# A gated linear attention layer on eight cores: a prefix that begins block by block

### What is the reference?

```python
hn = rmsnorm(x, norm_mix_g)
proj = hn @ w_in
q, k, v, r, a_low = split(proj)
log_a = log_sigmoid(a_low @ w_a2 + b_a) / 16
lc = cumsum(chunks(log_a), axis=2)               # chunks of 64 tokens
lend = lc[:, :, -1:]
g_chunk = exp(lend[:, :, 0])
d_state = einsum('bcshd,bcshv->bchdv', k * exp(lend - lc), v)
s_next = g_chunk[..., None] * s + d_state        # over the chunks
...
o = o + einsum('bclhd,bchdv->bclhv', q * exp(lc), s_prev)
h = x + (rmsnorm(o, norm_g) * silu(r)) @ w_out
out = rmsnorm(h + swiglu(rmsnorm(h, norm_ffn_g)), final_norm_g)
```

### What was edited?

- The transposed tokens and the key weights of the first pair come interleaved by block in one tensor, `first_blocks`, in five transfers of 1, 1, 2, 2 and 2 blocks.
- ScalarE and VectorE split tokens and weights one block at a time, and TensorE makes the low-rank product and the keys of a block as it comes.
- The first pair's squares are taken from its token rows, as for the other pairs; GpSimd's and TensorE's sums go. The first rows are loaded ahead of the second pair's transposed tokens.
- The second pair's keys go to banks 6 and 7, the first pair's outer products to banks 3 and 4. So the second keys no longer wait for the first decayed keys; the third keys wait until the first outer products are copied out of theirs.
- TensorE's order: the second low-rank product and gates move, the third low-rank product stands among the first outer products, the third gates after them. The orders of ScalarE and VectorE are rewritten to fit. 16 products instead of 12 warm TensorE at the start.

```diff
 RING = 8
-WARMING = 12
+WARMING = 16
+FIRST = ((0, 1), (1, 2), (2, 4), (4, 6), (6, 8))
...
         xT_hi = [sb(f"xT_hi{n}", XT + 16 * KB * n, [P, KD, OWN], F32R) for n in range(2)]
         xT_raw = [sb(f"xT_raw{n}", XT + 16 * KB * n + 8 * KB, [P, KD, OWN]) for n in range(2)]
-        xT_first_raw = sb("xT_first_raw", RINGS + 16 * KB, [P, KD, OWN])
...
+        def block_of(k):
+            return next(n for n, (first, end) in enumerate(FIRST) if first <= k < end)
+        def banks_k(p):
+            return BANKS_G if p == 1 else BANKS_K
+        def banks_g(p):
+            return BANKS_K if p == 0 else BANKS_G
...
-                    for part, loaded in ((slice(0, KD // 2), xT_first), (slice(KD // 2, KD), xT_loaded[0])):
-                        sp.dma_start(xT_raw_of(p)[:, part, :], xT[0, :, part, :]).then_inc(loaded, 16)
+                if p == 1:
+                    for part, loaded in ((slice(0, KD // 2), xT_half), (slice(KD // 2, KD), xT_loaded[1])):
+                        sp.dma_start(xT_raw[1][:, part, :], xT[0, :, part, :]).then_inc(loaded, 16)
                     return
-                sp.dma_start(xT_raw_of(p)[:, :, :], xT[p]).then_inc(xT_loaded[p % 2], 16)
+                sp.dma_start(xT_raw[p % 2][:, :, :], xT[p - 1]).then_inc(xT_loaded[p % 2], 16)
...
             sp.dma_start(first_in[:, :], first_small).then_inc(first_loaded, 16)
-            load_xT(0)
-            load_keys(0)
+            for n, (k, end) in enumerate(FIRST):
+                sp.dma_start(first_raw[:, k:end, :], first_blocks[:, k:end, :]).then_inc(block_loaded[n], 16)
             sp.dma_start(wa2_raw[:, :], w_a2).then_inc(wa2_loaded, 16)
-            load_keys(2)
-            load_keys(4)
+            load_x(0)
             sp.dma_start(b_gate[:, :], gate_bias).then_inc(bias_loaded, 16)
-            load_keys(6)
+            load_xT(1)
             sp.dma_start(const_in[:, :], const_small).then_inc(const_loaded, 16)
-            load_xT(1)
             load_x(1)
-            load_x(0)
...
-            def low_rank_high(p):
-                if p == 0:
+            def first_rank(k):
+                if k == 0:
                     pe.wait_ge(wa_ready, 2)
-                else:
-                    pe.wait_ge(aT_done, p)
+                pe.wait_ge(first_lo, k + 1)
+                pe.matmul(ps[0:6 * RANK, BANK_A, 0:OWN], wa_for_hi[:, k, :], xT_hi[0][:, k, :], start=k == 0, stop=False)
+                ins = pe.matmul(ps[0:6 * RANK, BANK_A, 0:OWN], wa_for_lo[:, k, :], xT_lo[0][:, k, :], start=False,
+                                stop=k == KD - 1)
+                if k == KD - 1:
+                    ins.then_inc(a_done, 1)
+            def low_rank(p):
+                pe.wait_ge(aT_done, p)
                 for k in range(KD):
                     if k % 4 == 0:
-                        pe.wait_ge(xT_hi_done, 2 * p + k // 4 + 1)
+                        pe.wait_ge(xT_hi_done, 2 * (p - 1) + k // 4 + 1)
                     pe.matmul(ps[0:6 * RANK, BANK_A, 0:OWN], wa_for_hi[:, k, :], xT_hi[p % 2][:, k, :], start=k == 0,
                               stop=False)
-            def low_rank_low(p):
                 for k in range(KD):
                     if k % 2 == 0:
-                        pe.wait_ge(xT_lo_done, 4 * p + k // 2 + 1)
+                        pe.wait_ge(xT_lo_done, 4 * (p - 1) + k // 2 + 1)
                     ins = pe.matmul(ps[0:6 * RANK, BANK_A, 0:OWN], wa_for_lo[:, k, :], xT_lo[p % 2][:, k, :], start=False,
                                     stop=k == KD - 1)
                 ins.then_inc(a_done, 1)
-            def low_rank(p):
-                low_rank_high(p)
-                low_rank_low(p)
             def gates(p):
                 pe.wait_ge(aT_done, p + 1)
...
-            def first_sums():
-                pe.wait_ge(squares_added, 3)
-                for i in range(NT):
-                    for k in range(2):
-                        ins = pe.matmul(ps[:, BANK_R, 2 * i:2 * i + 2], xT_squares[:, k, tok(i)], ones[:, 0:2].bitcast(F32),
-                                        start=k == 0, stop=k == 1)
-                ins.then_inc(first_summed, 1)
             def key_rows(p, i, k):
-                return three(ps[:, BANKS_K[i], :], xT_hi[p % 2][:, k, tok(i)], xT_lo[p % 2][:, k, tok(i)],
+                return three(ps[:, banks_k(p)[i], :], xT_hi[p % 2][:, k, tok(i)], xT_lo[p % 2][:, k, tok(i)],
                              wk_hi[:, k, :], wk_lo[:, k, :], k == 0, k == KD - 1)
...
-                pe.wait_ge(key_done, 2 * (p - 1) + i + 1)
+                if p > 1:
+                    pe.wait_ge(key_done, 2 * (p - 1) + i + 1)
+                if p == 2:
+                    pe.wait_ge(g_added, KD - NT + i + 1)
...
-                if n >= 2:
+                if c >= 2 or p > 1:
                     pe.wait_ge(g_added, n - 1)
+                elif p == 1:
+                    pe.wait_ge(g_added, KD)
                 for i in range(NT):
-                    ins = three(ps[:, BANKS_G[c % 2], :], x_hi[p % 2][:, i, tok(c)], x_lo[p % 2][:, i, tok(c)],
+                    ins = three(ps[:, banks_g(p)[c % 2], :], x_hi[p % 2][:, i, tok(c)], x_lo[p % 2][:, i, tok(c)],
...
             pe.wait_ge(ones_ready, 1)
             for n in range(WARMING):
                 pe.matmul(ps[:, BANKS_G[1], :], ones[:, 0:P], ones, start=True, stop=True)
-            low_rank(0)
-            for k in range(KD):
+            first_rank(0)
+            first_keys(0)
+            first_rank(1)
+            for k in range(1, KD):
+                if k + 1 < KD:
+                    first_rank(k + 1)
                 first_keys(k)
-                if k == 1:
-                    gates(0)
-                if k == 2:
-                    first_sums()
-            low_rank_high(1)
+            gates(0)
+            low_rank(1)
+            keys(1, 0, 0, 6)
             decays(0, 0)
-            low_rank_low(1)
-            keys(1, 0, 0, 2)
-            gates(1)
-            keys(1, 0, 2, 4)
+            keys(1, 0, 6)
+            keys(1, 1, 0, 2)
             decays_passed(0, 0)
             decays(0, 1)
-            keys(1, 0, 4)
-            keys(1, 1, 0, 2)
+            keys(1, 1, 2, 5)
+            gates(1)
+            keys(1, 1, 5)
             decays_passed(0, 1)
-            keys(1, 1, 2)
-            for p in range(1, PAIRS):
-                if p == 1:
-                    decays(p, 0)
-                    low_rank(p + 1)
-                else:
-                    keys(p, 0, 0, 4)
-                    decays(p, 0)
-                    keys(p, 0, 4)
+            for c in range(KD):
+                if c == 4:
+                    low_rank(2)
+                if c == 6:
+                    decays(1, 0)
+                outer(0, c)
+            decays_passed(1, 0)
+            decays(1, 1)
+            gates(2)
+            for p in range(2, PAIRS):
+                keys(p, 0, 0, 1)
+                if p == 2:
+                    decays_passed(1, 1)
+                keys(p, 0, 1, 4 if p > 2 else 7)
+                decays(p, 0)
+                keys(p, 0, 4 if p > 2 else 7)
                 decays_passed(p, 0)
                 decays(p, 1)
-                if p > 1:
-                    low_rank(p + 1)
-                    keys(p, 1)
-                    if p < PAIRS - 1:
-                        decays_passed(p, 1)
-                if p > 1:
-                    gates(p + 1)
+                low_rank(p + 1)
+                keys(p, 1)
+                if p < PAIRS - 1:
+                    decays_passed(p, 1)
+                gates(p + 1)
                 for c in range(KD):
                     outer(p - 1, c)
-                    if p == 1 and c == 0:
-                        decays_passed(p, 1)
-                        gates(p + 1)
...
                     act.wait_ge(k_done, 2 * (p - 1))
                 k = slice(4 * n, 4 * n + 4)
-                if p == 0 and n == 0:
-                    act.wait_ge(xT_first, 16)
+                if p == 1 and n == 0:
+                    act.wait_ge(xT_half, 16)
                 else:
-                    act.wait_ge(xT_loaded[p % 2], 16 * (p // 2 + 1))
-                hi(xT_hi[p % 2][:, k, :], xT_raw_of(p)[:, k, :]).then_inc(xT_hi_done, 1)
-            def first_squares(n):
-                act.activation(xT_squares[:, 4 * n:4 * n + 4, :], xT_first_raw[:, 4 * n:4 * n + 4, :], ACT.Square)\
-                    .then_inc(xT_squared, 1)
+                    act.wait_ge(xT_loaded[p % 2], 16 * ((p - 1) // 2 + 1))
+                hi(xT_hi[p % 2][:, k, :], xT_raw[p % 2][:, k, :]).then_inc(xT_hi_done, 1)
+            def first_blocks_hi(k):
+                act.wait_ge(block_loaded[block_of(k)], 16)
+                hi(xT_hi[0][:, k, :], xT_first_raw[:, k, :]).then_inc(first_hi, 1)
+                act.activation(wk_hi[:, k, :], wk_raw[:, k, :], ACT.Copy, scale=gain[:, 0, k:k + 1])\
+                    .then_inc(wk_hi_done, 1)
...
                     n = 2 * p + i
```

(227 more changed lines are left out.)

### What did one profiled run look like?

One profiled execution on the slowest core, in us unless ns is written; L12 is line 12 of the kernel. 1 busy time (PEld: TensorE's weight loads), 2 busy tenths in 40 slices (PEclk: granted clock), 3 DMA queues, 4 the chain that ended last, 5 costly groups with the idle time before them and its releaser, 6 DMA issues.

```text
span 519.6 us, 6346 instructions; the slowest of 8 cores (515.6 to 519.6 us)
## 1 busy us (share of the span) xinstructions
PE 504.4 (97%) x2380; PEld 419.6 (81%) x2380; DVE 326.1 (63%) x543; ACT 277.7 (53%) x460; POOL 26.9 (5%) x27
## 2 busy tenths in 40 slices
PE   6899999999999999999999999999999999999994
PEld 4678788888888888788888888888888888888884
DVE  3769858484847575684455476767665666654644
ACT  3569845454555434263355664766555655554642
POOL 1301101010102010000000000000000000000001
PEclk8799999999999999999999999999999999999998
DMA  7931304040404005054344267676666666666652
GB/s 188 348 132 66 139 0 163 0 163 1 163 1 173 0 1 161 2 161 120 105 138 124 81 182 208 169 198 176 186 188 188 188 181 188 181 188 195 192 153 82
DMA packets 32926, 71.08 MB, mean 137 GB/s; under 512 B 3488, under 2 KB 3744, under 8 KB 32000
## 3 DMA queue, kind: packets, MB, share of 16 engines
q1 hardware_dynamic: 32752, 70.41, 45.3%
q10 hardware_dynamic: 144, 0.26, 0.1%
HBM read 69.61 MB, written 1.05 MB: 136 GB/s over the span
## 4 chain that ended last, share of the span: by engine, by line
PE 90%; DVE 4%; DMA 3%; ACT 2%; issue 1%; SPq 0%; DVEq 0%; ACTq 0%
PE ps L522 16%; PE ps L523 16%; PE ps L526 16%; PE ps L355 11%; PE ps L357 11%; PE ps L356 11%; DMA wk_raw<-w_qk 2%; PE ps L368 1%; PE ps L425 1%; PE ps L424 1%; PE ps L375 1%; PE ps L655 1%; DMA ring_raw<-w_qk 1%; ACT ring_hi L792 1%; PE ps L543 1%; PE ps L605 1%
## 5 line engine op out<-in xcount | busy, mean ns | idle before, releaser
L1179 DVE SCALAR_TENSOR_TENSOR ring_lo<-ring_raw,first_in,ring_hi 128x512 fp32r<-128x512 f32 x144 | 100.8, 748 | 29.9 <-ACT ring_hi L792 29.4
L792 ACT ACTIVATE ring_hi<-ring_raw,first_in 128x512 fp32r<-128x512 f32 x144 | 96.4, 720 | 35.1 <-DMA ring_raw<-w_gu 11.5
L522 PE MATMUL ps<-ring_hi,hT_hi 128*128 128x512 f32 x176 | 69.6, 396 | 0.0
L523 PE MATMUL ps<-ring_hi,hT_lo 128*128 128x512 f32 x176 | 68.6, 390 | 0.0
L526 PE MATMUL ps<-ring_lo,hT_hi 128*128 128x512 f32 x176 | 54.3, 390 | 0.0
L355 PE MATMUL ps<-wk_hi,xT_hi 128*128 128x512 f32 x128 | 51.6, 403 | 1.0 <-DVE key L1158 0.6
L357 PE MATMUL ps<-wk_hi,xT_lo 128*128 128x512 f32 x128 | 51.0, 398 | 0.0
L356 PE MATMUL ps<-wk_lo,xT_hi 128*128 128x512 f32 x128 | 51.0, 398 | 0.0
L355 PE MATMUL ps<-key_hi,x_hi 128*128 128x512 f32 x112 | 44.5, 397 | 0.5 <-DVE GT L1169 0.2
L356 PE MATMUL ps<-key_lo,x_hi 128*128 128x512 f32 x112 | 43.7, 391 | 0.0
L357 PE MATMUL ps<-key_hi,x_lo 128*128 128x512 f32 x112 | 43.7, 390 | 0.0
(11 more groups left out here) (196 smaller groups left out, 915.0 us busy)
## 6 DMA issues: line engine op xcount, KB each, us to landing
ring_raw<-w_gu SPq DMA_DIRECT2D x88, 256.0 KB, 3.6
ring_raw<-w_down SPq DMA_DIRECT2D x44, 256.0 KB, 3.1
x_stage<-x SPq DMA_DIRECT2D x8, 1024.0 KB, 8.2
ring_raw<-w_vr SPq DMA_DIRECT2D x32, 256.0 KB, 2.8
xT_raw<-xT SPq DMA_DIRECT2D x7, 1024.0 KB, 6.0
ring_raw<-w_out SPq DMA_DIRECT2D x16, 256.0 KB, 3.1
wk_raw<-w_qk SPq DMA_DIRECT2D x4, 512.0 KB, 9.8
ring_raw<-w_qk SPq DMA_DIRECT2D x8, 256.0 KB, 5.5
```

Source lines behind the costliest of these rows:

```text
L522: pe.matmul(ps[:, banks[t], :], l_hi[:, k, tok(t)], w_hi, start=first, stop=False)
L523: pe.matmul(ps[:, banks[t], :], l_lo[:, k, tok(t)], w_hi, start=False, stop=False)
L792: act.activation(ring_hi[u % RING][:, :], ring_raw[u % RING][:, :], ACT.Copy, scale=by)\
L1179: dve.scalar_tensor_tensor(out=ring_lo[slot][:, :], in0=ring_raw[slot][:, :], scalar=by, in1=ring_hi[slot][:, :].bitcast(F32), op0=ALU.mul ...
```

### How fast was the old version?

| what | value |
|---|---|
| device time, median of 3 | 541.86 us (541.4 to 542.45) |
| profiled execution, span of the slowest core (core 4) | 519.6 us |
| spans of the 8 cores | 515.6 to 519.6 us |
| PE busy | 504.4 us (97%), 2380 matmuls |
| VectorE (DVE) busy | 326.1 us (63%) |
| ScalarE (ACT) busy | 277.7 us (53%) |
| granted TensorE clock, mean of core 4 | 0.986 |

### What was predicted before the run?

TensorE was taken as the bound, fed in the prefix through DMA, ScalarE and VectorE. A gain of 7 us less 9 of waits gave -2, with half a chance of 2 us more from low clock: 543.8 us, range 538.5 to 547.5.

### What happened to the run time?

Slower: a run takes 1.6% more time than it did.

| | device time | ratio to before, 95% interval |
|---|---|---|
| before | 541.86 us | |
| changed | 551.95 us | 1.0162 (1.0129 to 1.0195) |
| the same pair on another chip | before 521.78 us, changed 531.6 to 531.7 us | 1.0182 (1.0158 to 1.0207) |

The change makes the kernel slower by 1.6 to 1.8%. In the executions behind the 551.95 us TensorE was granted a mean clock of about 0.93 on all cores. The clock beside the 541.86 us of before was not recorded; the profile of before is another execution, with a span of 519.6 us and a clock of 0.986.

What follows compares the result with a forecast made beforehand.

Steps and rivals of the forecast that it cites:

- Slower rather than faster: Whole kernel: the forecast's direction, with chances of 0.50 slower, 0.14 same and 0.36 faster.
- yardstick: Start of the low-rank product the prediction called the third, at 71.01 us before; claimed to move to 73 us.
- 7 us of surviving gain: Prefix on TensorE: second keys were to end near 41.7 us instead of 48.6, leaving 7 us of 9 saved.
- 9 us of new waits: TensorE's added waits behind the start, at the bank copies and the third gates' chain, set against 7 us of gain.
- 3.7 us at the first bank copy: TensorE was to wait 3.7 us because late second squares put other work ahead of VectorE's first copy, near 48 us.
- 1.3 at the sixth: Sixth bank copy: the third squares standing ahead of it were to cost 1.3 us.
- 3.2 at the third decays: Third gates, multiplied after the outer products: their chain was to end near 70 us, TensorE arriving at 67, waiting 3.2.
- 0.8 behind them: A further wait of 0.8 us claimed just behind the wait for the third gates' chain.
- second low-rank product was to end near 28 us: Second pair: its tokens were to land at 22 to 24 us, so this product would end near 28 us.
- The low clock, half a chance of 2 us: TensorE: a low clock may follow the new gaps as it did the old, half a chance of 2 us more.
- the first theory after it: Recorded before the run of the start alone: the start is a gain, 2 to 3 us survive, 538.5 to 540.5 us.
- The strongest case for the other side: Full clock, DMA and ScalarE chains 2 to 3 us earlier than summed, most of 7 us surviving: 538.5 us.

### Why was the prediction wrong: the direction held, the size did not?

**The main cause.** The time is lost in the new orders of work behind the start, not in the start or in the banks. ScalarE takes the squares of the second pair only after the first keys are split (from 40.9 us), and those of the third pair only after the third low-rank result; TensorE multiplies the third gates only after all eight outer products. On each occasion TensorE runs ahead and waits: 2.85, 0.8 and 3.0 us on core 0, and a low clock follows the last of them. With the squares and the third gates moved ahead, and only the order of work changed, the ratio to the kernel before fell from 1.0182 to 1.0041; with the squares alone ahead it was 1.0095, with the gates alone 1.0120. With the old start put back and only the new banks and orders kept it was still 1.0157. With the orders mended, the new start and the new banks together leave 0.4% over the kernel before; the banks were not changed alone.

The Trainium skill, "PSUM — Partial Sum Buffer", section "Engine vs sequencer instructions", says that the queues of ScalarE and VectorE are strict FIFO. The traces agree: ScalarE sat idle for 2.7 us ahead of the third low-rank result while the third squares stood behind it in program order, and once they stood in front they ran in that gap.

**Slower rather than faster: right.** The forecast was 543.8 us, 1.9 above the kernel before, in a range from 538.5 to 547.5; the measured 551.95 us is 10.1 above it. The prediction took the start of the fourth low-rank product, which it called the third, as a yardstick, since both kernels have done the same work there, and weighed 7 us of surviving gain against 9 us of new waits. The sign held, at odds that it put at one half; the yardstick moved by some 7 us instead of 2.

**The waits, one by one: nearly right in size.** It gave 3.7 us at the first bank copy, 1.3 at the sixth, 3.2 at the third decays and 0.8 behind them. Measured on core 0: 2.85, 0.8, 3.0, and none behind them, where TensorE ran at the low clock. The squares of a tile, put at 1.25 us, took 1.14 to 1.16. It had the first copy near 48 us and it came at 48.8; the third gates' chain near 70 and it came at 71.3.

**The gain that was to survive, 7 us: the step that failed.** The prediction had the second keys done near 41.7 us instead of 48.6. On core 0 the gain was 1.4 us: TensorE had the second keys and all decays of the first pair behind it at 43.7 us, against 45.1 in the kernel before (what it does next, changed kernel and kernel before, core 0):

```profile
43.71 0.40 PE L355 MATMUL ps<-key_hi,x_hi 128*128 128x512 f32 x1
```
```profile
45.06 0.39 PE L424 MATMUL ps<-gate_hi,tri 128*128 128x512 f32 x1
```

These 1.4 us gained, less 6.7 us of waits and about 1.6 us of low clock behind the last of them, make a loss of 6.9 us, of the 7.4 us by which the yardstick moved on this core. Three things made the 7 us too large.

- The kernel before was read on its slowest core, where the fourth low-rank product begins at 70.8 us. On the other seven it begins at 67.2 to 68.8. The slowest core was an exception: its granted clock was low from about 20.6 to 27.3 us, where TensorE had work without end, while on the other seven it was 1.00 from 20 to 80 us. That alone inflated the saving by about 3 us (first keys end at 29 us on core 0, not 32, against 22.6 in the changed kernel).
- The second low-rank product was to end near 28 us and ended at 30.4. It could begin only at 27.1 us, behind a wait of 3.8 us for the first low-rank result, and its two halves took 1.54 and 1.75 us at the low clock instead of the 0.93 each that they take at the full one.
- What the early start leaves is then under 1 us: under the same orders the second keys begin at 30.40 us with the new start (core 0) and at 31.33 with the old one (core 1), the first bank copy at 48.83 against 49.62. The second tokens, which the next pair hangs on, did not come earlier: 1 MB of the first pair's rows now stands ahead of them, and their halves landed at 23.4 and 24.6 us on core 0, against 22.0 in the kernel before. The prediction had this landing right, at 22 to 24 us.

**The low clock, half a chance of 2 us: too little.** On core 0 it came twice in bound stretches ahead of the fourth low-rank product, at 27 to 30.8 us and at 71.5 to 75 us, at 1.2 GHz by the granted clock of 0.50 (a matmul of 512 columns every 0.43 us instead of 0.23), and cost about 1.5 us each time. The hole ahead of the third decays was followed by it within 4 us on 23 of 24 cores, in two profiles of the changed kernel and one of the kernel with the old start and the new orders. The Trainium skill, "TensorE: Matmul & The Clock Gate", section "Part 1: The HAM clock gate", says that the clock is gated by how busy TensorE has been, between those two levels. The trace agrees, in that each of these two stretches of core 0 follows a hole, of 3.75 and 3.0 us.

**Behind the yardstick: not in the sum.** The changed kernel loses another 2 us behind the fourth low-rank product (452.3 us from there to the end on core 0, against 450.0 before). Part of it is seen near 215 us, where TensorE waits for the last outer products' bank: 2.6 us against 1.3 before on core 0, and a granted clock of 0.58 behind it, against 1.00. The kernel with squares and gates ahead has this product as early as before, and yet is 0.4% slower; the spans of its cores behind that product are a median of 451.6 us, against 449.6 before and 450.3 with the old start and new orders. In both kernels the chain to that bank copy comes from a transfer of query weights, 7.7 us long in the changed one and 6.9 before on core 0. The kernels with the new start, whose query weights come from a tensor of their own, tend to longer times there, but the cores scatter by 2 us and more, and no run changed that tensor alone: this stays open.

**The start.** That the early start is worth its own time was taken for granted, in the prediction and in the first theory after it, and it is wrong: the start alone, with the banks and orders of before, was slower by 0.7% (1.0050 to 1.0092). Interleaving the key weights with the tokens lets the keys begin early but finishes the low-rank product only with the last block, and the gates behind it come in at 25.7 us instead of 23.7 on core 0. This loss does not add to that of the orders: with them the old start is as slow as the new one, within the intervals. The strongest case for the other side, a full clock and most of the 7 us surviving at 538.5 us, was not near: even the kernel with squares and gates both ahead stayed above the kernel before.

### What carries over to other kernels?

An earlier start is worth only what reaches the chain that the next stage hangs on: find that chain first (here tokens, low-rank product, gates, decays, bank copy), and ask of every early product whether it moves the chain's head. When the engines' orders are rewritten, put work with no late inputs (squares, roots) into the idle stretches ahead of an instruction that waits, because everything behind it waits too, and issue a product early if a long chain follows it; the squares of two pairs and the gates of one, out of place, cost 1.4% here. Read the kernel before on several cores: if the slowest is slow for a reason of its own, a sum that starts from it has that reason as a gain.

### What did the runs show of the hardware?

What the low clock costs depends on where it falls. In one profile of the kernel before, the granted clock was 0.50 on core 0 from about 8 to 14.5 us and on core 4 from about 10.3 to 13.3 us. Nothing of that shows later: on both cores TensorE then waited 1.7 us for the split low-rank weights from VectorE, and began the first gates product at 19.04 and 18.89 us. Core 4 had a second low stretch, from about 20.6 to 27.3 us, and core 0 did not. TensorE was busy for all of the 20 to 30 us stretch on both, at a granted clock of 1.00 on core 0 and 0.66 on core 4. The window of core 0 (length, busy of PE, PEld, DVE, ACT, POOL, clock, DMA):

```profile
20.00:30.00 10.00, 10.00 (x53) 8.49 (x53) 8.88 (x19) 5.99 (x10) 0.04 (x1) 1.00 0.66 229
```

It holds 53 matmuls, that of core 4 35, and the fourth low-rank product came 3.1 us later on core 4.

A hole of the same length need not be followed by a low clock. The 2.85 us at the first bank copy were followed by full-speed matmuls on core 0 of the changed kernel (0.23 us each from 49.98 us) and by 0.43 us each on core 1 of the kernel with the old start. Of the 24 cores of two profiles of the changed kernel and one of that with the old start, all with this hole, 16 show the granted clock at or near 0.50 within 4 us behind it, and 8 show 1.00 throughout.
